# A transpose of the attention weights is issued ahead of a head's value product instead of behind it

### What is the reference?

```python
def attend(q_nope, q_rope, k_nope, k_rope, v):
    s = (jnp.einsum('bqhd,bkhd->bhqk', q_nope, k_nope)
         + jnp.einsum('bqhr,bkr->bhqk', q_rope, k_rope))
    p = jax.nn.softmax(s.astype(jnp.float32) * ATTN_SCALE, axis=-1).astype(v.dtype)
    return jnp.einsum('bhqk,bkhd->bqhd', p, v)
```

### What was edited?

In the steps where a head's value product is due (the third of each eight from the second group on, and the seventh of each eight), TensorE's program has `turn(n - 2)` ahead of `values(h)` instead of behind it. Seven of the eight value products move; the last one, behind the loop, stays. The waits, the instructions and the programs of the other engines are the same.

```diff
                 if n < 32:
                     scores(n)
-                if i == 2 and p:
-                    values(2 * p - 1)
-                if i == 6:
-                    values(2 * p)
                 if n == 32:
                     out_part(0, 1).then_inc(wo_mm, 1)
...
                     pooled(0)
                 if n >= 2:
                     turn(n - 2)
+                if i == 2 and p:
+                    values(2 * p - 1)
+                if i == 6:
+                    values(2 * p)
                 if n in (30, 31, 32):
                     pooled(n - 29)
                 if n == 31:
```

### Where does the old version spend its time?

The page is one execution under the profiler, slowest core; times in us unless marked ns, Lnnn a source line. Parts: engine busy times, 40 slices in busy tenths (PEclk is TensorE's granted clock), DMA queues, the critical chain, the costliest instruction groups (busy, mean ns, idle before and its releaser), DMA issues.

```text
span 899.6 us, 12259 instructions
## 1 busy us (share of the span) xinstructions
PE 885.8 (98%) x4754; PEld 738.9 (82%) x4754; DVE 694.5 (77%) x859; ACT 426.2 (47%) x633; POOL 200.7 (22%) x167
## 2 busy tenths in 40 slices
PE   8999999999999999999999999999999999999996
PEld 6776688888888888888888888989898988888885
DVE  4655898789997699967787484778686787877796
ACT  4655567435335444333324332645454456645464
POOL 1322200310003100001002753100000200495551
PEclk9999999999999999999999999999999999999999
DMA  9999943235473453588874242865657535875854
GB/s 358 420 415 422 415 146 102 81 129 192 147 177 106 116 165 117 188 250 323 297 300 158 94 140 96 185 224 141 141 165 198 127 139 188 307 223 187 234 187 187
DMA packets 36886, 184.08 MB, mean 205 GB/s; under 512 B 4412, under 2 KB 5820, under 8 KB 26717
## 3 DMA queue, kind: packets, MB, share of 16 engines
q1 hardware_dynamic: 32384, 146.73, 44.0%
q0 software_dynamic: 3968, 35.65, 16.1%
q10 hardware_dynamic: 476, 0.92, 0.3%
HBM read 177.39 MB, written 37.75 MB: 239 GB/s over the span
## 4 chain that ended last, share of the span: by engine, by line
PE 91%; DVE 3%; DMA 2%; ACT 2%; issue 1%; SPq 0%; ACTq 0%; DVEq 0%
PE pp L2337 41%; PE pp L2647 17%; PE pp L2367 17%; PE pp L2252 5%; PE pp L2228 3%; PE pp L2613 2%; DMA ada_raw<-in_w_ada_dram 2%; PE pp L2258 1%; PE pp L2604 1%; PE pp L2605 1%; DVE softmax_stats L1854 1%; DMA ada_raw<-in_w_scale_dram 1%; DVE pt_lo L1869 1%; ACT U L1140 0%; PE pp L2436 0%
## 5 line engine op out<-in xcount | busy, mean ns | idle before, releaser
L2337 PE MATMUL pp<-h_hi,w_hi 128*128 128x512 f32 x544 | 212.9, 391 | 0.0
L2337 PE MATMUL pp<-h_hi,w_lo 128*128 128x512 f32 x544 | 211.8, 389 | 0.0
L2337 PE MATMUL pp<-h_lo,w_hi 128*128 128x512 f32 x544 | 211.8, 389 | 0.0
L1569 DVE TENSOR_TENSOR w_lo<-w_raw,w_hi 128x1024 fp32r<-128x1024 f32 x68 | 92.0, 1353 | 64.4 <-ACT w_hi L931 63.6
L931 ACT ACTIVATE w_hi<-w_raw 128x1024 fp32r<-128x1024 f32 x68 | 71.8, 1056 | 130.7 <-PE pp L2337 121.1
L2337 PEld LDWEIGHTS pp<-h_hi,w_lo 128*128 128x128 f32 x544 | 102.1, 188 | 21.5
L2337 PEld LDWEIGHTS pp<-h_hi,w_hi 128*128 128x128 f32 x544 | 102.2, 188 | 21.1 <-DVE w_lo L1569 0.3
L2337 PEld LDWEIGHTS pp<-h_lo,w_hi 128*128 128x128 f32 x544 | 102.2, 188 | 20.4
L2647 PE MATMUL pp<-wo_hi,side_hi 128*128 128x512 f32 x224 | 87.3, 390 | 0.0
L2647 PE MATMUL pp<-wo_hi,side_lo 128*128 128x512 f32 x224 | 87.2, 389 | 0.0
L2647 PE MATMUL pp<-wo_lo,side_hi 128*128 128x512 f32 x224 | 87.1, 389 | 0.0
(11 more groups left out here) (367 smaller groups left out, 1930.0 us busy)
## 6 DMA issues: line engine op xcount, KB each, us to landing
w_raw<-in_wb_dram SPq DMA_DIRECT2D x68, 512.0 KB, 3.7
ada_raw<-in_w_ada_dram SPq DMA_DIRECT2D x15, 2048.0 KB, 13.3
w_out_sums<-in_w_out_dram POOLq DMA_DIRECT2D x16, 1024.0 KB, 10.1
w_gate_raw<-in_w_gate_dram SPq DMA_DIRECT2D x16, 1024.0 KB, 6.7
wo_raw<-w_out_sums SPq DMA_DIRECT2D x16, 1024.0 KB, 5.0
wo_raw<-in_w_out_dram SPq DMA_DIRECT2D x12, 1024.0 KB, 4.8
wa_raw<-in_wa_dram SPq DMA_DIRECT2D x14, 288.0 KB, 7.9
UG<-in_xT_dram SPq DMA_DIRECT2D x7, 512.0 KB, 8.6
```

What stands on the lines that cost most here:

```text
L1569: eng.tensor_tensor(lane(wb_lo, n % KW), lane(wb_raw, n % KW), lane(wb_hi, n % 2), ALU.subtract).then_inc(wb_lo_done, 1)
L2337: mm = eng.matmul(ps[i][:], w, x, start=(kk == 0 and m == 0), stop=(kk == KT - 1 and m == 2))
```

### How long did it take before?

| | |
|---|---|
| median of 3 runs | 901.12 us (900.99 to 909.34) |
| the profiled execution: its time, its span | 901.4 us, 899.6 us |
| TensorE busy | 885.8 us, 98% of the span |
| VectorE busy | 694.5 us, 77% |
| ScalarE busy | 426.2 us, 47% |
| GpSimd busy | 200.7 us, 22% |
| TensorE on the chain of work that ended last | 91% |
| granted TensorE clock, mean | 0.998 |

### What was predicted before the run?

The prediction took TensorE to bound the attention stage. Its terms summed to 0 saved and 0 lost, to some 0.1 us at each of seven places, giving 901.1 us, with 900.0 to 902.6 us as the range.

### Faster or slower?

About level: a run takes 0.21% more time than it did.

The changed kernel took 903.72 us (median of 22 runs, 902.09 to 904.73) against 901.10 us before (22 runs: 21 from 900.81 to 901.66 us and one, not explained, at 909.34). The ratio of the times is 1.0021, with a 95% interval of 1.0012 to 1.0029: a small loss, clear of noise. The changed kernel's 22 runs fall in two groups: ten from 902.09 to 902.90 us and twelve from 903.72 to 904.73 us. Its median is the lowest time of the upper group, so the two medians alone stand further apart (1.0029) than that ratio. The profiled execution, at 902.25 us with a span of 900.4 us, is one of the lower group.

A forecast was written before the change was run, and what follows sets the result against it.

The forecast's parts named there:

- the wait for the low half: Ahead of the value product, 614.70 to 615.22 us in step 10: claimed to move to the transposes at the same length.
- a mere swap: Behind the wait, value product (4.2 us) and six transposes (0.57 us to the next matmul) only swap; 0 saved, 0 lost.
- wait for the same semaphore count: Transposes issued first cannot fill the gap: they overwrite the banks the low half is read from, so wait like the value product.
- the high half is not released later than before: ScalarE may overwrite the first block's high half once the value product is done, near 620.2; it starts at 620.29 already.
- the value product's PSUM bank comes free in time: Value product ends about 0.6 us later, but its VectorE gate starts at 622.01 us, so bank 6 frees at the same time.
- the way to the slower side: ScalarE's high half released some 0.3 us later at seven places, all passed by VectorE to TensorE: 2.1 us, 903.2 us.
- the sum: Over the attention stage: 0 saved and 0 lost, to some 0.1 us at each of seven places for switching matmul shapes.

### Why was the prediction wrong?

The main cause: in step 30 the transposes, issued ahead of the value product, wait 1.9 us for VectorE's normalization of block 28, a wait that the value product's 4.2 us used to cover; and after that idle stretch TensorE's clock is halved in some executions, in the one that was profiled for 3.4 us, which costs 1.6 us more. With step 30 alone put back into its old order the kernel took 901.09 us against 901.04 before; with step 30 alone turned round it took 902.65 us; with the old order everywhere and only that wait added, 902.59 us; with the changed order and the normalization moved forward on VectorE, 900.90 us.

- Forecast: the wait for the low half moves from the value product to the transposes at the same length. Right for the low half: the waits for it come to 1.5 us before and 1.1 us after in all in the profiled executions, and with six places turned the kernel keeps its time.
- Forecast: the order of the two blocks is else a mere swap, since the transposes "wait for the same semaphore count" as the value product. This is the step that failed. They wait for two counts: the low half of the block before, and the normalized block itself. The second was never listed among TensorE's waits, because the value product stood in front of it. Block n is turned in step n + 2. In step 10 the low half does cover it: VectorE normalized block 8 by 613.86 us and was done with the low half of block 7 at 614.73 us, in this order. So it is at six of the seven places, by the order of VectorE's program. In its step 29 that program has the low half of block 27 and the maximum of block 29 ahead of the normalization of block 28. So in step 30 the low half was done at 723.30 us and the normalization at 725.08 us, 2.2 us behind the start of the last score matmul (722.89 us). One step was read and taken seven times; the last of the seven differs.
- What else is special in that step was not tested by itself. TensorE has no projections of further heads left there (3.1 us from the scores of step 29 to those of step 30), so less stands between the steps. VectorE has a side tile more to do, but this did not set the start of the low half of block 27: ScalarE's high half, which that operation reads, was itself only done at 722.31 us, and the side tile at 722.28 us.
- Forecast: the high half is not released later than before, and the value product's PSUM bank comes free in time. Right within 0.1 us: in step 10 both operations started 0.34 and 0.35 us earlier, in an execution that ran 0.4 us ahead.
- Forecast, as the way to the slower side: 0.3 us at each of seven places, 903.2 us. The time came near to it by another mechanism, which is chance. Six places cost nothing, and the seventh cost 1.2 us or 2.8 us.
- Forecast 901.1 us within 900.0 to 902.6 us; measured 903.72 us, 2.6 us more than before. About 1.2 us of it is the wait: 1.75 us more in step 30, less 0.49 us in step 31. There the kernel before had itself waited, 0.53 us, for a low half that stood behind a 2.3 us operation in VectorE's queue, and later transposes meet less of that wait. The rest is the clock, 1.6 us in the twelve of 22 runs of the upper group (median 903.87 us), whose lower edge is the median of all; no term of the sum allowed for it. The ten runs of the lower group, at 902.09 to 902.90 us, lie 1.2 us above the forecast with their median.

VectorE had the input of the normalization of block 28 4.2 us before it began with it (720.07 to 724.27 us). In that time it idled for 0.59 us ahead of the side tile, and it took the normalization there only when its program was changed to say so. The Trainium skill, TensorE: Matmul & The Clock Gate, in the section on architectural detail (the array is 16x 32x32), describes VectorE's queue as a strict FIFO; by that rule an operation that is ready does not pass one that stands before it, and the trace agrees.

### What carries over to other kernels?

Before an instruction is moved forward on the engine that sets the time, list every semaphore that it waits for, and read in the trace when each is met, at each place where the move applies: a wait that another instruction covers appears in no list of waits. Where one wait is held to cover another because the same engine signals both, read that engine's program at every place too: here one step of 34 has them in the other order, and the move costs time there alone. A new idle stretch on TensorE can cost more than its length: here it is 1.2 us net in one group of runs and 2.8 us in the other. One early normalization on VectorE, in a stretch in which it idled, took both away.

### What did the runs show of the hardware?

One idle stretch of 1.9 us on a TensorE that had been busy until then was followed in many executions by a fall of the granted clock. Three kernels have that stretch, and 19 of their 42 runs lie in the upper group (12 of 22, 4 of 10, 3 of 10). Of their three profiled executions one lies in the upper group, and it shows the fall; the other two show a clock of 1.00 behind the same idle stretch. Of the 51 runs that were taken beside these experiments of the kernel before, of the one with step 30 put back and of the one with the early normalization, none was above 901.64 us; their longest waits in the attention stage are 0.5 us, and the kernel before has none above 1.1 us anywhere. (Of the 22 runs of the kernel before that were taken beside the changed kernel, one was at 909.34 us; it has no trace, and its cause stays open.) That the clock fell in each of the other 18 runs of the upper group is inferred, from their times and from their mean granted clocks: 15 of all 19 have 0.995 and four 0.997, while the 23 runs of the lower groups have 0.997 to 0.999. A fall like the profiled one, 3.4 us at half the clock in 902 us, takes 0.002 off the mean. What decides it in a given run stays open.

The clock also falls at the end of every profiled execution. Worked out from the windows of 1 us, this is 3.6 us behind the end of TensorE's last matmul in the kernel before, 5.1 us with the bare wait and 2.0 us with step 30 alone turned round. It costs nothing there, as TensorE has no more work, but it may be why the mean clocks differ within one group of runs.

The windows of 1 us show 0.50 or 1.00 of full speed, and values between only where the clock changed. These are the two levels that the Trainium skill names in TensorE: Matmul & The Clock Gate, Part 1, 1.2 and 2.4 GHz; the trace agrees, as far as a share of full speed can show it. At 0.50 the 512-column matmuls came every 0.43 us, at 1.00 every 0.23 us.
